# Front and side projections in three one-pass products, and a shorter candidate list for the expert picks

**Profiler page.** One profiled execution on the slowest core, in us unless ns is written; L12 is line 12 of the kernel. 1 busy time (PEld: TensorE's weight loads), 2 busy tenths in 40 slices (PEclk: granted clock), 3 DMA queues, 4 the chain that ended last, 5 costly groups with the idle time before them and its releaser, 6 DMA issues.

```text
span 3115.0 us, 50181 instructions
## 1 busy us (share of the span) xinstructions
PE 2862.1 (92%) x17409; PEld 2424.2 (78%) x17409; DVE 2298.3 (74%) x4481; ACT 1343.7 (43%) x2156; POOL 312.4 (10%) x382
## 2 busy tenths in 40 slices
PE   7999989776899999999999998978882899999998
PEld 5655577556799999999999997767772788888887
DVE  3265474989977777777777776366769998888897
ACT  3122242215844444444444443122532766666664
POOL 0000000004511111111111110000002300000010
PEclk8999999887999999999999999999996999999999
DMA  5532212653268787878777775133241388889886
GB/s 237 200 88 80 69 65 98 261 197 137 106 240 267 284 287 257 291 255 295 247 254 256 247 256 177 65 114 107 98 158 46 110 318 316 319 317 318 313 310 226
DMA packets 164479, 645.12 MB, mean 207 GB/s; under 512 B 15617, under 2 KB 49569, under 8 KB 125217
## 3 DMA queue, kind: packets, MB, share of 16 engines
q1 hardware_dynamic: 135520, 434.15, 40.5%
q0 software_dynamic: 28864, 209.76, 18.2%
HBM read 624.02 MB, written 19.79 MB: 207 GB/s over the span
## 4 chain that ended last, share of the span: by engine, by line
PE 79%; DVE 16%; DMA 2%; ACT 2%; issue 1%; DVEq 0%; SPq 0%; ACTq 0%
PE ps L742 79%; DVE hot L2122 3%; DVE hot L2117 1%; DVE hot L2120 1%; DMA ring<-in_w_mod 1%; DVE topi L2021 1%; DVE topi L2029 1%; DVE sc L2023 1%; DVE osq L1957 1%; DVE top L2026 0%; DVE top L2018 0%; PE ps L851 0%; DVE rs L1654 0%; DMA xT<-in_x_t 0%; DMA ring<-in_s_bc 0%
## 5 line engine op out<-in xcount | busy, mean ns | idle before, releaser
L742 PE MATMUL ps<-h2a,ehi 128*128 128x384 f32 x2048 | 521.7, 335 | 1.4 <-DVE elo L2132 1.4
L1616 ACT ACTIVATE ehi<-ring 128x1024 fp32r<-128x1024 f32 x256 | 271.4, 1060 | 357.5 <-PE ps L742 356.0
L2167 DVE TENSOR_TENSOR elo<-ring,ehi 128x1024 fp32r<-128x1024 f32 x256 | 313.2, 1223 | 104.4 <-ACT ehi L1616 104.3
L742 PEld LDWEIGHTS ps<-h2a,ehi 128*128 128x128 f32 x2048 | 373.0, 188 | 11.7 <-DVE elo L2132 1.9
L742 PE MATMUL ps<-h2b,ehi 128*128 128x192 f32 x2048 | 346.6, 272 | 1.8 <-DVE elo L2132 1.8
L742 PE MATMUL ps<-h2a,elo 128*128 128x384 f32 x1024 | 343.7, 336 | 0.0
L689 POOL DMA_INDIRECT gbuf<-in_expert_rows,gidx x192 | 181.9, 947 | 1588.8 <-DVE yg L2155 1466.8
L742 PEld LDWEIGHTS ps<-h2b,ehi 128*128 128x128 f32 x2048 | 320.0, 191 | 13.2 <-DVE elo L2132 2.1
L2132 DVE TENSOR_TENSOR elo<-ring,ehi 128x1024 fp32r<-128x1024 f32 x256 | 311.9, 1219 | 9.2 <-ACT ehi L1589 9.2
L742 PE MATMUL ps<-hT,ring 128*128 128x512 f32 (+1 forms) x896 | 308.0, 503 | 0.0
L742 PE MATMUL ps<-h2b,elo 128*128 128x192 f32 x1024 | 280.9, 274 | 0.0
(11 more groups left out here) (346 smaller groups left out, 4828.8 us busy)
## 6 DMA issues: line engine op xcount, KB each, us to landing
ring<-in_experts SPq DMA_DIRECT2D x512, 512.0 KB, 5.5
ring<-in_w_mod SPq DMA_DIRECT2D x48, 1024.0 KB
ring<-in_w_side SPq DMA_DIRECT2D x24, 1024.0 KB
ring<-in_w_front SPq DMA_DIRECT2D x12, 1024.0 KB
ring<-in_w_merge SPq DMA_DIRECT2D x16, 768.0 KB
ring<-in_w_q SPq DMA_DIRECT2D x12, 1024.0 KB
gate_scratch<-spill SPq DMA_DIRECT2D x48, 256.0 KB, 2.0
gateA<-gate_scratch SPq DMA_DIRECT2D x4, 3072.0 KB
```

The source lines that it names most:

```text
L742: return pe.matmul(out, w, x, start=start, stop=stop, **k)
L1616: act.activation(ehi[:, 2 + k % 2, :], ring[:, (u + k) % RING, DM:2 * DM], ACT.Copy).then_inc(vhi_ready, 1)
L2167: v.tensor_tensor(elo[:, r, DM:2 * DM], ring[:, r, DM:2 * DM], ehi[:, 2 + b, :].bitcast(F32), ALU.subtract).then_inc(vlo_ready, 1)
```

**Old kernel.**

| | before |
|---|---|
| median of 3 runs | 3117.69 us (3116.98 to 3119.5) |
| the profiled execution, its time | 3116.8 us |
| its span in the trace | 3115.0 us |
| mean granted TensorE clock | 0.961 |
| TensorE matmul busy | 2862.1 us (92%) |
| VectorE busy | 2298.3 us (74%) |
| ScalarE busy | 1343.7 us (43%) |
| GpSimd busy | 312.4 us (10%) |
| chain that ended last | PE 79%, DVE 16%, DMA 2%, ACT 2% |

**Task.**

```python
for i in range(2):
    h, hc = modulate(rmsnorm(x, norm1_g), sh1, sc1), modulate(rmsnorm(xc, norm1_g), sh1c, sc1c)
    u, q, k, v, g, gs, gr = split(h @ w_in)          # widths 512 x 5, 1024, 1024; the same for hc
    y, yc = mixer(...)                               # S5(u), retention(q, k, v), gates g, gs, gr
    x = x + g1 * y                                   # in layer 0 the context too
    x = x + g2 * peer(modulate(rmsnorm(x, norm2_g), sh2, sc2))
    ...
# peer, for each token and each of 8 heads:
top_s, top_i = top_k(s, 16)                          # for both halves of the key, over 128 scores each
cand_s = top_s[half 0][:, None] + top_s[half 1][None, :]
best_s, best_j = top_k(cand_s.reshape(256), 16)      # then softmax, gelu(x . u) and the sum over v
```

**Change tried.** Every weight tile of a front unit, and of a side unit of layer 0, is copied by ScalarE to float32r (the high part), and VectorE subtracts it from the ring's tile (the low part). The normed activation is split the same way: ScalarE writes the high part with the shift, VectorE the rest. TensorE then runs three float32r products for each fp32 product. The first front unit goes through its three kinds of product in turn, so that the low parts are needed later, and takes four banks. The scaled activation of layer 0 is kept where x stood, so x is loaded again later. The sides of layer 1 stay fp32, on an input that GpSimd adds up again from both parts. In the S5 stage of layer 0 TensorE does the next iteration's first weights ahead of the columns, and its taps behind the third side unit. The candidate pairs are cut to 64, in four blocks of rows, and the rank of a pick is worked out from its place by other arithmetic.

```diff
-CANDS = TOPK + (TOPK - 1) * TOPK // 2
+CAND_ROWS = ((0, 1, 16, 0), (1, 4, 8, 16), (4, 8, 4, 40), (8, 16, 1, 56))
+CANDS = 64
...
+        def scaled(l, k, s):
+            return (hs1 if l else xT)[:, k, s]
+        def low_part(l, k, s):
+            return (hLo1 if l else hLo0)[:, k, s]
+        def front_high_at(k):
+            return wA[:, :] if k % 2 else wX[:, 0, :]
+        def side_high_at(n):
+            return wA[:, :] if n % 2 else wX[:, n // 10, :]
...
+                elif kind == "front" and l:
+                    pool.wait_ge(lo_ready, KD * (l + 1))
+                    pool.tensor_tensor(hL, hHi[:, :, CTX:TL].bitcast(F32), hLo1[:, :, CTX:TL].bitcast(F32),
+                                       ALU.add).then_inc(h_rebuilt, 1)
+                elif kind == "ret" and l == 0:
+                    pool.wait_ge(proj_out, 18)
+                    pool.dma_start(xT[:, :, :], a["x_t"]).then_inc(x_again, 16)
...
-                        w = slot(f, 2 * KD, P)
+                        high, low = front_high_at(k), elo[:, f % RING, :]
+                        pe.wait_ge(fwh_ready, FRONT_UNITS * l + k + 1)
                         if k < 4:
-                            wide = slot(f, KD, 256)
-                            for t in range(TL // P):
-                                for c in range(KD):
-                                    if k + t == 0:
-                                        pe.wait_ge(h_ready, KD * norms_before(("norm1", l, 0)) + c + 1)
-                                    rows = (hT[:, c, 3 - t:TL:4]
-                                            if k < 2 else hT[:, c, t * P:(t + 1) * P])
-                                    last = mm(ps[:, b + t // 2, (t % 2) * 256:(t % 2) * 256 + 256],
-                                              rows, wide[:, c, :], c == 0, c == KD - 1)
+                            def token_rows(part, t, c):
+                                s = slice(3 - t, TL, 4) if k < 2 else slice(t * P, (t + 1) * P)
+                                x = hHi[:, c, s] if part < 2 else low_part(l, c, s)
+                                w = (low if part == 1 else high)[:, c * 256:c * 256 + 256]
+                                o = ps[:, (0, 1, 6, 7)[t], 0:256] if k == 0 else ps[:, b + t // 2, (t % 2) * 256:(t % 2) * 256 + 256]
+                                return mm(o, x, w, part + c == 0, part == 2 and c == KD - 1)
+                            if k == 0:
+                                for part in range(3):
+                                    if part == 1:
+                                        pe.wait_ge(fwl_ready, FRONT_UNITS * l + 1)
+                                    for c in range(KD):
+                                        if part == 0:
+                                            pe.wait_ge(h_ready, KD * norms_before(("norm1", l, 0)) + c + 1)
+                                        if part == 2:
+                                            pe.wait_ge(lo_ready, KD * l + c + 1)
+                                        for t in range(TL // P):
+                                            last = token_rows(part, t, c)
+                            else:
+                                pe.wait_ge(fwl_ready, FRONT_UNITS * l + k + 1)
+                                for t in range(TL // P):
+                                    for part in range(3):
+                                        for c in range(KD):
+                                            last = token_rows(part, t, c)
                         else:
+                            pe.wait_ge(fwl_ready, FRONT_UNITS * l + k + 1)
                             for j in range(2):
                                 for c in range(KD):
-                                    last = mm(ps[:, b + j, :], w[:, j * KD + c, :], hT[:, c, :], c == 0, c == KD - 1)
+                                    s_ = slice((j * KD + c) * P, (j * KD + c + 1) * P)
+                                    mm(ps[:, b + j, :], high[:, s_], hHi[:, c, :], c == 0, False)
+                                    mm(ps[:, b + j, :], low[:, s_], hHi[:, c, :], False, False)
+                                    last = mm(ps[:, b + j, :], high[:, s_], low_part(l, c, slice(0, TL)), False, c == KD - 1)
...
+                        if l:
+                            pe.wait_ge(h_rebuilt, 1)
+                        else:
+                            pe.wait_ge(swl_ready, 3 * i + k + 1)
                         for j in range(2):
                             for c in range(KD):
-                                last = mm(ps[:, b + j, 0:w_], w[:, j * KD + c, :], hT[:, c, lo:hi],
-                                          c == 0, c == KD - 1)
+                                if l:
+                                    last = mm(ps[:, b + j, 0:w_], w[:, j * KD + c, :], hL[:, c, :],
+                                              c == 0, c == KD - 1)
+                                else:
+                                    high, low = side_high_at(3 * i + k), elo[:, v % RING, :]
+                                    s_ = slice((j * KD + c) * P, (j * KD + c + 1) * P)
+                                    mm(ps[:, b + j, :], high[:, s_], hHi[:, c, :], c == 0, False)
+                                    mm(ps[:, b + j, :], low[:, s_], hHi[:, c, :], False, False)
+                                    last = mm(ps[:, b + j, :], high[:, s_], hLo0[:, c, :], False, c == KD - 1)
...
-                        columns(i)
                         if ahead:
                             arrived(pe, u + 4 * (i + 1))
+                        if ahead and not l:
+                            weights(i + 1, 0)
+                        columns(i)
+                        if ahead and l:
                             weights(i + 1, 0)
                             taps(i + 1)
+                        if ahead:
                             weights(i + 1, 1)
                         side(2, i)
+                        if ahead and not l:
+                            taps(i + 1)
...
+            def front_high(l, k):
+                f = BASE[("front", l, 0)] + front_at(l, k)
+                arrived(act, f)
+                act.activation(front_high_at(k), ring[:, f % RING, :], ACT.Copy).then_inc(fwh_ready, 1)
+            def side_high(n):
+                v = BASE[("s5", 0, 0)] + 4 * (n // 3) + 1 + n % 3
+                arrived(act, v)
+                act.activation(side_high_at(n), ring[:, v % RING, :], ACT.Copy).then_inc(swh_ready, 1)
...
-                    shifted(st, hT, TL, 0, 0)
+                    else:
+                        front_high(l, 0)
...
+                        if k + 2 < FRONT_UNITS:
+                            front_high(l, k + 2)
...
+                        n = 3 * i + k + 2
+                        if not l and n < 12:
+                            if n == 10:
+                                act.wait_ge(u2_ps, 4)
+                            side_high(n)
...
+            def front_low(l, k):
+                r = (BASE[("front", l, 0)] + front_at(l, k)) % RING
+                dve.wait_ge(fwh_ready, FRONT_UNITS * l + k + 1)
+                v.tensor_tensor(elo[:, r, :], ring[:, r, :], front_high_at(k).bitcast(F32), ALU.subtract).then_inc(fwl_ready, 1)
+            def side_low(n):
+                r = (BASE[("s5", 0, 0)] + 4 * (n // 3) + 1 + n % 3) % RING
+                dve.wait_ge(swh_ready, n + 1)
+                v.tensor_tensor(elo[:, r, :], ring[:, r, :], side_high_at(n).bitcast(F32), ALU.subtract).then_inc(swl_ready, 1)
...
-                    normed(st, rs1, TL, hT, 0, lambda k, s: gain[:, l, 0, k, s:s + 1], h_scaled)
+                    normed(st, rs1, TL, None, 0, lambda k, s: gain[:, l, 0, k, s:s + 1], h_scaled)
+                    front_low(l, 0)
+                    for k in range(KD):
+                        dve.wait_ge(h_ready, KD * norms_before(st) + k + 1)
+                        for side in range(2):
+                            s_ = slice(256 * side, 256 * side + 256)
+                            last = v.scalar_tensor_tensor(low_part(l, k, s_), scaled(l, k, s_), modT[:, l, 0, k, side:side + 1],
+                                                          hHi[:, k, s_].bitcast(F32), ALU.add, ALU.subtract)
+                        last.then_inc(lo_ready, 1)
+                    front_low(l, 1)
...
+                    for k in range(2, FRONT_UNITS):
+                        front_low(l, k)
...
+                        if not l:
+                            side_low(3 * i)
                         states(i)
+                        if not l:
+                            side_low(3 * i + 1)
                         if ahead:
                             phases(i + 1)
                             if not early:
                                 kernel_in(i + 1)
                             kernel_out(i + 1)
+                        if not l:
+                            side_low(3 * i + 2)
...
-                            for tb in range(2):
```

(104 more changed lines are left out.)

**Outcome.** About level: a run takes 0.4% more time than it did.

| | before | after |
|---|---|---|
| median, 6 runs each | 3118.56 us (3116.98 to 3120.23) | 3131.89 us (3127.61 to 3135.57) |
| ratio to before, 95% interval | | 1.004 (1.0029 to 1.0051) |
| span of the profiled execution | 3115.0 us | 3130.6 us |
| TensorE matmul busy | 2862.1 us, 17,409 instructions | 2852.3 us, 17,921 |
| TensorE weight loads busy | 2424.2 us | 2508.0 us |

What follows compares the result with a forecast made beforehand. The prediction took TensorE to set the time in the three stages touched, with VectorE becoming the pace in the sides. Fronts 28, sides 19 and picks 10 make 57, less 5 for unplaced waits: 52 us less, 3066 us, range 3044 to 3090.

Steps and rivals of the forecast that it cites:

- 1.39 ns a column for three products from the merge: Layer 1's merge ran three products at 1.39 ns a column; fronts, at 1.78 in fp32, would match it despite narrow width.
- 14 us less per front: Each layer's front projection would save 14 us of a possible 19, as low parts come one VectorE pass later.
- the pace of the S5 turns: Layer 0's S5 stage with sides: VectorE, already busy 81 of 100 us, would set the time after three added subtractions.
- a gain of 38 us, leaving 19: Layer 0's sides, 98,304 columns, would save 38 us on TensorE; waits would return half, leaving 19 us.
- the picks 10 us: Searching 72 fewer elements, less longer rank arithmetic, plus building both halves together: 5 us in two of three passes.
- the third pass, expected to give nothing: One of three pick passes would hide behind TensorE and weight loads, so no saving was counted.
- strongest way to the other side: Side-unit splits queue behind VectorE's state work; TensorE waits 8 us for each of 12 units: 3125 us; slower given 0.04.
- gains of at most 76 and 10: Upper limit of 76 us from both fronts (19 each) and layer 0's sides (38), and 10 us from the picks.

**Why the prediction was wrong.**

The forecast was 3066 us, 52 us less; the kernel took 3131.89 us, 13.3 more than before. **The largest cause is the strided stationary operand of two front units in each layer**: with neighbouring tokens there and nothing else changed, the kernel took 0.9949 of the kernel before in place of 1.004, about 28 us less. The second is the order of work in the turns of the S5 stage in layer 0 (26 us less when one side unit and its low part ran earlier, ahead of the next turn's weights and taps), and the third a late copy in layer 1 (9 us less with it made earlier).

The strided units load their activations as weights with a step of four fp32 elements. One such load was seen at 330 ns against 188 for neighbouring tokens, and in a steady stream the load, not the product, paces TensorE: 233 ns per instruction. In fp32 this nearly hid: a unit of 32 products, two instructions each, took 14.93 us with the stride and 13.81 without. With three one-pass instructions for each product the load is paid three times: 22.4 us with the stride, 11.4 without, which is also the forecast. So the new form shortened a front unit of neighbouring tokens by 2.4 us and lengthened a strided one by 7.5. The same move to neighbouring tokens in the fp32 kernel gave only 5 us. Both kernels with neighbouring tokens leave out the token order that the S5 branch needs.

The Trainium skill, on its page "Advanced Engine Details and Errata", section "SBUF Cachelines", says that SBUF has lines of 16 bytes and that an access pattern needs at least two hits on a line to run at full rate. Every fourth fp32 token is one hit per line, and the trace agrees: 233 ns against 118 ns. No run tried a step of two or three, so where the limit lies is not shown here.

Point by point:

- **The prediction took 1.39 ns a column for three products from the merge and held that the front's narrower products would run at it too.** This is the step that failed first. The merge loads contiguous operands (188 to 192 ns a load). The rate held for the front units that are contiguous too: 96 instructions in 11.33 us are 118 ns, or 0.461 ns a column for each product, against 0.465 in the merge. It did not hold for the other two units, at 0.91 ns. The trace of before showed their weight loads at 329 ns against 200, and the prediction did not look at the weight loads by stretch.
- **It took 14 us less per front.** The fronts took 2.2 and 9.8 us more. The strided units cost 11 us each above the forecast rate (22.4 against 11.4 us). The late start of layer 1 cost a further 7.3 us: TensorE's first product came 9.3 us after the first scaled chunk, where it had been 2.0, because one ScalarE copy stood behind all the shifts. With that copy put ahead of the shifts and nothing else changed, layer 1's front shrank by 7.35 us. The prediction had the low parts in mind here and missed the high part.
- **It made VectorE the pace of the S5 turns and let waits return half of a gain of 38 us, leaving 19.** The direction of the loss was right, the mechanism and the size were not. Instead of 19 us less, the stage took 8.4 us more. VectorE was busy for 37.7 us of a turn of 54.7, not full; it stood idle for 16.5 us. The cause is a line of waits: the next iteration's S5 kernel (qk and gk) on VectorE, the low part behind it, the third side unit on TensorE, the taps behind that, and VectorE again. Moving the taps alone left the turn at about 51.7 us, since the drive (the products of u that VectorE's states start from) stood behind the same unit. With the third unit taken out of the line and the same subtractions on VectorE, a turn took 46.1 us and the kernel 0.9958 of before. Against 52.4 us before, 3 turns x 6.3 us = 19 us (15.4 us over the whole stage): near the forecast size, but only in that other order.
- **It gave the picks 10 us.** This term held within 2 us: 5.6 and 2.9 us. The search over 64 took 219 ns against 293 over 136, 74 ns less where 75 was forecast; the third pass, expected to give nothing, gave 1.0 us between its two reciprocals (98.2 to 97.2).
- **Its strongest way to the other side** was waits for the split of side units, with 3125 us. By its own terms it adds up to more: 12 waits of 8 us are 96 us, against gains of at most 76 and 10, which gives 3128 us or more. It named a real part (TensorE waited 19.9 us for low parts in the S5 stage), but not the larger one; that the kernel came out near this time is no sign that its mechanism held.

With the strided loads, the line in the S5 turns and the late copy mended together, the kernel took 3075.56 us, 0.9855 of before, with the token order left out. That is some 45 us of the 52 forecast. Layer 0's front and the S5 stage then gave 15.1 and 15.9 us, near their terms of 14 and 19, but layer 1's front only 4.8 of 14. So most of what the three-product form was to save is there; what failed was how the form meets the layout and the order of this kernel.

A part of the S5 loss is the clock. TensorE had products under way for only 3.2 of the 8.9 us before the third side unit; then it issued that unit's products 0.43 us apart (213.29, 213.72) in place of 0.23 later, at a granted clock of 0.50 from 212.7 to 216.4 us: it ran at 1.2 GHz, not at 2.4. The unit took 13.0 us where an undisturbed one takes 48 x 0.231 = 11.1, so about 1.9 us of the turn's 54.7. With the third unit taken out of the line the clock was 1.00 over the turn.

What stays open: whether the wait for unit 2's low part (7.0 us in layer 1 with neighbouring tokens, 8.8 with all three edits) goes if that subtraction stands ahead of the powers, and what it costs to give the S5 branch its token order without strided loads. Neither was tried.

**What to carry to other kernels.**

Before a product is split into more, cheaper passes, look at the weight load of each instruction, by stretch: a load that hides behind a slow pass becomes the pace when the pass is halved, and it is paid once per pass. A rate measured on contiguous operands does not hold for strided ones. When operand preparation is added for an engine that works in a loop with another, follow the whole loop: place the new work so that the consumer's long unit runs beside the producer's long work, since two engines can still take strict turns when each looks well used, as here at 83% and 69% of a turn.

**What was not expected of the hardware.**

The subtraction of two whole SBUF tiles in layer 1's powers took 4.97 us in place of 0.72 while GpSimd added up the sides' input (9.08 us). It ended 0.6 us after GpSimd did:

```profile
1967.70 0.72 DVE L1910 TENSOR_TENSOR phase<-cst,s5p 128x544 f32<-128x544 f32 x1
1968.45 4.97 DVE L1911 TENSOR_TENSOR phase<-phase,scr 128x544 f32<-128x544 f32 x1
1973.46 0.72 DVE L1912 TENSOR_TENSOR phase<-phase,scr 128x544 f32<-128x544 f32 x1
```

In layer 0, where GpSimd adds nothing, the same line took 0.72 us; in the run with neighbouring tokens, where the powers are on TensorE's path, it took 5.02. The Trainium skill, page "SBUF — State Buffer", section "SBUF: two separate sides", says that VectorE and GpSimd share one pair of ports as an exclusive lock, which a VectorE operation with two SBUF inputs takes for a whole instruction against a GpSimd operation that reads SBUF, as this one does. The blocked operation agrees with that. Four operations just ahead of it, on two SBUF operands that are both broadcast, ran within the same GpSimd instruction's time at 0.71 to 0.72 us. The rows do not separate two readings of this: that broadcast operands leave GpSimd alone, or that GpSimd itself waited while these operations followed a subtraction begun just before it (1963.59 against 1963.76 us) without a gap.
